# First attention task's maxima computed beside the projection, and small work spread over the first attention slots

## The edit

- The first task's eight row pieces are computed and their maxima taken during projection tiles 11 to 14, two per tile, all in bank 7. GpSimd makes this task's shift once the projection has ended.
- Behind the projection only group 0's second compression product and the transposes of tile 14 come before slot 0. Slots 0 to 4 also hold the last tile's norm and split; its transposes come at slot 5, and go to other banks (2, 6, 7).
- Group 1's first compression product moves from slots 0 and 1 to slots 6 and 7, its later steps to slots 9, 12 and 14 or 15, into bank 2. Silu and the sigmoid of the gates stand together in slot 8; the first gate is waited for at the first turn.
- The first task over group 0's compressed keys may have its rows from slot 5 on instead of 10.
- The compression's norm has small tiles of its own (columns of `xa`) instead of those of the heads' norm.

Core of the diff:

```diff
-COMPRESS_FILL = {0: (0, 1), 1: (2, 3)}
-COMPRESS_OUT, COMPRESS_NEXT, COMPRESS_LAST = 3, 5, 9
+EARLY = 8
+EARLY_TILE = NTILES - 1 - EARLY // 2
+LAST = NTILES - 1
+KEYS_0 = 2
+HEADS_LAST = 5
+COMPRESS_FILL = {6: (0, 1), 7: (2, 3)}
+SECOND_1, VALUES_1, ROOT_1, KEYS_1 = 9, 10, 12, 14
...
-    slots, at = [], 0
+    slots, at = [], EARLY
+    early = [(p,) + pieces[p] for p in range(EARLY)]
     for u in range(len(units) + LAG + 4):
         slot = dict(n=u, pieces=[], unit=None, values=None, turn=None, sum=None, final=None, evacuate=None)
         ahead = units[min(u, len(units) - 1)][0] + MAXIMA - 1
-        while at < len(pieces) and pieces[at][0] <= ahead and (tasks[pieces[at][0]][1] != "cmp" or u > COMPRESS_LAST) and (
+        while at < len(pieces) and pieces[at][0] <= ahead and (tasks[pieces[at][0]][1] != "cmp" or u > KEYS_0 + 2) and (
...
+        def turned_heads(T):
+
+            return (2, 6, 7, P) if T == LAST else (4, 5, 6, 0)
+
+        def compress_bank(g):
+            return 2 if g else 7
...
+            pool.wait_ge(proj_done, NTILES)
+            make_shift(0)
...
-            evacuate_transposes(NTILES - 1)
-
-            act.wait_ge(glog_done, NTILES)
-            for g in range(GROUPS):
-                ins = nc.scalar.activation(glog[g][:, :, :], glog[g][:, :, :], ACT.Sigmoid)
-            ins.then_inc(gate_done, 1)
-            compressed_root(2)
+            projected(LAST)
+            evacuate_transposes(LAST - 1)
+            compressed_root(1)
+            heads_root(LAST)
 
             for slot in slots:
-                if slot["n"] == COMPRESS_OUT - 1:
-                    compressed_silu(1, 3)
-                if slot["n"] == COMPRESS_OUT:
-                    compressed_keys(0, 4)
-                if slot["n"] == COMPRESS_NEXT + 1:
-                    compressed_root(4)
-                if slot["n"] == COMPRESS_LAST:
+                if slot["n"] == 2:
+                    high_heads(LAST)
+                if slot["n"] == KEYS_0 + 1:
+                    compressed_keys(0, 3)
+                if slot["n"] == HEADS_LAST:
+                    evacuate_transposes(LAST)
+                if slot["n"] == SECOND_1 - 1:
+                    compressed_silu(1, 4)
+                    act.wait_ge(glog_done, NTILES)
+                    for g in range(GROUPS):
+                        ins = nc.scalar.activation(glog[g][:, :, :], glog[g][:, :, :], ACT.Sigmoid)
+                    ins.then_inc(gate_done, 1)
+                if slot["n"] == ROOT_1 - 1:
+                    compressed_root(3)
+                if slot["n"] == KEYS_1:
                     compressed_keys(1, 6)
...
+            def row_maximum(at, n, r0, heads, c, w):
+                dve.wait_ge(rows_done, at + 1)
+                after(dve, shift_done, 0, n - MAXIMA + 1)
+                nc.vector.tensor_reduce(nmx[:, n % MAXIMA, c // HALF, r0:r0 + heads],
+                                        bank[:, 7 if at < EARLY else at % 2, 0:heads * w].rearrange("p (r n) -> p r n", r=heads),
+                                        AX, ALU.max, negate=True).then_inc(max_done, 1)
+                if at + 1 == piece_end[n] and n in wide:
+                    dve.wait_ge(max_done, at + 1)
+                    nc.vector.tensor_tensor(nmx[:, n % MAXIMA, 0, :], nmx[:, n % MAXIMA, 0, :],
+                                            nmx[:, n % MAXIMA, 1, :], ALU.min).then_inc(both_done, 1)
...
+                if EARLY_TILE <= T + 1 < LAST:
+                    row_maximum(*early[2 * (T + 1 - EARLY_TILE)])
+                low_heads(T)
+                if EARLY_TILE <= T + 1 < LAST:
+                    row_maximum(*early[2 * (T + 1 - EARLY_TILE) + 1])
...
+            dve.wait_ge(proj_done, NTILES)
+            nc.vector.tensor_scalar(ones[:, :], ident[:, :], 0.0, 1.0, ALU.mult, ALU.add)
+            compressed_pads(0)
             compressed_values(0, 2)
+            heads_squares(LAST)
+            evacuate_keys(LAST - 1)
+            compressed_norm(0, 2)
+            heads_inverse(LAST)
+            heads_normed(LAST)
...
+                for piece in slot["pieces"]:
+                    row_maximum(*piece)
                 if last:
                     low_part(*last)
                 last = slot["unit"]
-                if slot["n"] == 0:
-                    compressed_norm(0, 2)
-                if slot["n"] == COMPRESS_NEXT:
+                if slot["n"] == 2:
+                    low_heads(LAST)
+                if slot["n"] == HEADS_LAST:
+                    evacuate_keys(LAST)
+                    pad_compressed(1, ident)
+                    compressed_pads(1)
+                if slot["n"] == VALUES_1:
                     compressed_values(1, 5)
-                if slot["n"] == COMPRESS_NEXT + 2:
-                    compressed_norm(1, 5, 4)
-                if slot["n"] == 0:
-                    dve.wait_ge(gate_done, 1)
+                if slot["n"] == ROOT_1:
+                    compressed_norm(1, 5, 3)
                 if slot["turn"] is not None:
 
                     n = slot["turn"]
+                    if n == 0:
+                        dve.wait_ge(gate_done, 1)
...
+            def rows(at, n, r0, heads, c, w):
+
+
+                i, kind, k0, keys, blocks, g = tasks[n]
+                if at < EARLY:
+                    b = 7
+                    after(pe, max_done, 0, at)
+                else:
+                    b = at % 2
+                    after(pe, max_done, 0, max(at - 1, EARLY))
+                    if at < EARLY + 2:
+                        pe.wait_ge(pcopy_done, LAST)
...
+                    if EARLY_TILE <= T < LAST and k in (3, 6):
+                        if T == EARLY_TILE and k == 3:
+                            pe.wait_ge(compress_act, 1)
+                        rows(*early[2 * (T - EARLY_TILE) + (k == 6)])
...
-            transposes(NTILES - 2)
-            pe.wait_ge(compress_act, 1)
+            pe.wait_ge(max_done, EARLY)
             compress_second(0)
-            transposes(NTILES - 1)
-
-            def rows(at, n, r0, heads, c, w):
-
-
-                i, kind, k0, keys, blocks, g = tasks[n]
-                after(pe, max_done, 0, at - 1)
-                masks = []
-                if kind == "cmp":
-                    masks.append((0, CW, cmask[:, i, :]))
-                else:
-                    if kind == "win" and i >= WIN // P and c == 0:
-                        masks.append((0, P, wstart[:, :]))
-                    if c + w == keys:
-                        masks.append((w - P, P, tri[:, :]))
-                for r in range(heads):
-                    o = bank[:, at % 2, r * w:(r + 1) * w]
-                    kh = kcAB[g][:, 0, :] if kind == "cmp" else kAB[g][:, 2 * (kind == "win"), k0 + c:k0 + c + w]
-                    ins = nc.tensor.matmul(o, q_tile(g, i)[:, r0 + r, :], kh, start=True, stop=not masks)
-                    for m, (a, mw, mask) in enumerate(masks):
-                        ins = nc.tensor.matmul(o[:, a:a + mw], identb[:, :], mask, start=False, stop=m == len(masks) - 1)
-                ins.then_inc(rows_done, 1)
+            transposes(LAST - 1)
...
-            pe.wait_ge(evq_done, NTILES)
-            pe.wait_ge(evk_done, NTILES)
             for slot in slots:
+                if slot["n"] == 1:
+                    pe.wait_ge(evq_done, LAST)
+                if slot["n"] == KEYS_0:
+                    pe.wait_ge(compress_dve, 2)
+                    compress_turn(0)
+                if slot["n"] == LAG:
+                    pe.wait_ge(evk_done, LAST)
+                if slot["n"] == KEYS_0 + 2:
+                    pe.wait_ge(compress_act, 3)
+                if slot["n"] == HEADS_LAST:
+                    transposes(LAST)
                 if slot["n"] in COMPRESS_FILL:
-                    if slot["n"] == 0:
-                        pe.wait_ge(compress_dve, 2)
+                    pe.wait_ge(evq_done, NTILES)
                     compress_first(1, COMPRESS_FILL[slot["n"]])
-                if slot["n"] == COMPRESS_OUT:
-                    pe.wait_ge(compress_dve, 3)
-                    pe.wait_ge(compress_act, 3)
-                    compress_turn()
-                if slot["n"] == COMPRESS_NEXT:
+                if slot["n"] == SECOND_1:
+                    pe.wait_ge(evk_done, NTILES)
                     pe.wait_ge(compress_act, 4)
                     compress_second(1)
-                if slot["n"] == COMPRESS_LAST:
-                    pe.wait_ge(compress_dve, 5)
-                    compress_turn()
-                if slot["n"] == COMPRESS_LAST + 1:
+                if slot["n"] == ROOT_1 + 1:
+                    pe.wait_ge(compress_dve, 4)
+                    compress_turn(1)
+                if slot["n"] == KEYS_1 + 1:
                     pe.wait_ge(compress_act, 6)
                 for piece in slot["pieces"]:
                     rows(*piece)
+                if slot["n"] == 0:
+                    pe.wait_ge(pcopy_done, NTILES)
```

(159 more changed lines are left out.)

17 lines of the change are left out of this document (6 added, 11 removed).

## The program it belongs to

```python
h = rms_norm(x, norm1_g)
a_b, a_c, a_x, q, kv, nsa_g, pool_in, sgu_in, merge_g = split_columns(h @ w_in)
out_b = nsa_mixer(q, kv, nsa_g, ...)
...
# nsa_mixer: 2 groups of 4 heads of 64; blocks of 32 positions, stride 16: 63 compressed keys
q = rms_norm(q, qk_g[0])
kc = rms_norm(silu(flat(k_c + pe) @ w1[0]) @ w2[0], qk_g[1])
vc = silu(flat(v_c + pe) @ w1[1]) @ w2[1]
o_c = softmax(mask(q @ kc * scale)) @ vc          # compressed
o_s = softmax(mask(q @ rms_norm(k_s) * scale)) @ v_s   # selected
o_w = softmax(mask(q @ rms_norm(k_w) * scale)) @ v_w   # window of 512
gt = sigmoid(gates)
o = gt[0] * o_c + gt[1] * o_s + gt[2] * o_w
```

## The kernel as it stood

| | us |
|---|---|
| median of 3 runs | 2129.2 |
| lowest, highest | 2122.8, 2131.96 |
| the profiled execution | 2122.28 |
| its span | 2120.6 |
| TensorE (PE) busy | 2049.9 (97%) |
| VectorE (DVE) busy | 1176.0 (55%) |
| ScalarE (ACT) busy | 741.3 (35%) |
| GpSimd (POOL) busy | 252.3 (12%) |

### Profiler output for the unedited kernel

The page is one execution under the profiler, slowest core; times in us unless marked ns, Lnnn a source line. Parts: engine busy times, 40 slices in busy tenths (PEclk is TensorE's granted clock), DMA queues, the critical chain, the costliest instruction groups (busy, mean ns, idle before and its releaser), DMA issues.

```text
span 2120.6 us, 26933 instructions
## 1 busy us (share of the span) xinstructions
PE 2049.9 (97%) x9802; PEld 1658.1 (78%) x9802; DVE 1176.0 (55%) x1867; ACT 741.3 (35%) x1207; POOL 252.3 (12%) x210
## 2 busy tenths in 40 slices
PE   7897999999899999999999999998999999999998
PEld 6896666665788888888788888887788888888886
DVE  7855777776222332234533422447877777777777
ACT  4443666666221111122211322324333333333332
POOL 1100133223000000000000000005311111111110
PEclk9997999999999999999999999999999999999999
DMA  6200000000112111111112111502112111221112
GB/s 164 51 1 0 1 1 1 1 1 16 45 45 65 40 45 45 54 55 45 36 55 65 35 50 45 188 1 60 40 50 59 56 43 49 59 59 40 53 56 90
DMA packets 148699, 98.88 MB, mean 47 GB/s; under 512 B 22204, under 2 KB 140174, under 8 KB 148622
## 3 DMA queue, kind: packets, MB, share of 16 engines
q1 hardware_dynamic: 147053, 97.46, 16.0%
q10 hardware_dynamic: 1568, 0.39, 0.1%
HBM read 93.64 MB, written 4.19 MB: 46 GB/s over the span
## 4 chain that ended last, share of the span: by engine, by line
PE 77%; DVE 2%; POOL 1%; issue 0%; ACT 0%; DVEq 0%; ACTq 0%; PEldq 0%; POOLq 0%
PE bank L2114 12%; PE bank L2115 12%; PE bank L2116 12%; PE bank L2267 11%; PE bank L2275 6%; PE bank L2276 6%; PE bank L2277 6%; PE bank L2216 4%; PE bank L2166 1%; PE bank L2164 1%; PE bank L2165 1%; PE bank L2020 1%; PE bank L1999 1%; PE bank L2025 1%; PE bank L2040 1%; PE bank L2042 1%
## 5 line engine op out<-in xcount | busy, mean ns | idle before, releaser
L2114 PE MATMUL bank<-actT_h,ring_h 128*128 128x512 f32 x832 | 325.1, 391 | 3.5 <-DVE ring_l L1491 3.5
L2115 PE MATMUL bank<-actT_l,ring_h 128*128 128x512 f32 x832 | 324.6, 390 | 0.0
L2116 PE MATMUL bank<-actT_h,ring_l 128*128 128x512 f32 x832 | 324.6, 390 | 0.0
L1491 DVE TENSOR_TENSOR ring_l<-raw,ring_h 128x1024 fp32r<-128x1024 f32 x84 | 85.6, 1019 | 355.0 <-ACT ring_h L981 354.7
L1759 DVE TENSOR_TENSOR x<-x,bank 128x1024 f32<-128x1024 f32 x176 | 212.3, 1215 | 39.1 <-PE bank L2267 38.8
L2114 PEld LDWEIGHTS bank<-actT_h,ring_h 128*128 128x128 f32 x832 | 156.8, 188 | 36.6 <-issue 3.9
L2116 PEld LDWEIGHTS bank<-actT_h,ring_l 128*128 128x128 f32 x832 | 156.7, 188 | 33.0
L2115 PEld LDWEIGHTS bank<-actT_l,ring_h 128*128 128x128 f32 x832 | 156.8, 188 | 32.4
L952 ACT ACTIVATE pT<-bank 128x512 f32<-128x512 f32 (+1 forms) x148 | 88.4, 597 | 107.9 <-PE bank L2025 106.0
L2275 PE MATMUL bank<-t_h,block_h 128*128 128x512 f32 x320 | 124.6, 389 | 0.8 <-ACT ffd L1173 0.8
L2277 PE MATMUL bank<-t_h,block_l 128*128 128x512 f32 x320 | 124.5, 389 | 0.0
(11 more groups left out here) (356 smaller groups left out, 4186.3 us busy)
## 6 DMA issues: line engine op xcount, KB each, us to landing
raw<-in_w_in SPq DMA_DIRECT2D x60, 512.0 KB, 3.6
raw<-in_w_up SPq DMA_DIRECT2D x44, 512.0 KB, 4.9
wd_raw<-in_w_down SPq DMA_DIRECT2D x22, 512.0 KB, 3.5
raw<-in_w_branch SPq DMA_DIRECT2D x32, 256.0 KB, 2.9
x_in<-in_x SPq DMA_DIRECT2D x8, 512.0 KB, 4.8
raw<-in_w_o SPq DMA_DIRECT2D x8, 512.0 KB, 3.5
x<-in_x SPq DMA_DIRECT2D x8, 512.0 KB, 10.2
out<-x SPq DMA_DIRECT2D x8, 512.0 KB, 2.6
```

The lines of the kernel that those rows point to most:

```text
L1491: nc.vector.tensor_tensor(dst, src, hi.bitcast(F32), ALU.subtract).then_inc(pl_done, 1)
L2114: nc.tensor.matmul(o, wh(k), ah(k)[:, cols], start=k == 0, stop=False)
L2115: nc.tensor.matmul(o, wh(k), al(k)[:, cols], start=False, stop=False)
L2116: ins = nc.tensor.matmul(o, wl(k), ah(k)[:, cols], start=False, stop=k == k_tiles - 1)
```

## Forecast, written ahead of the run

TensorE was taken as the limit almost everywhere except between projection and attention. Unit 9 coming 20 us earlier, less about 3 us for table loads, gave 17 us off 2129.2, or 2112 us, 80% between 2104 and 2121.

## On the chip

Run time stayed within half a per cent, down by 0.28%.

| | before | changed |
|---|---|---|
| median, us | 2124.72 (20 runs) | 2119.95 (20 runs) |
| lowest to highest, us | 2122.8 to 2131.96 | 2118.32 to 2122.1 |
| the profiled execution, us | 2122.28 | 2119.91 |
| its span, us | 2120.6 | 2118.2 |

The ratio is 0.9972, 95% interval 0.9965 to 0.9979: between the medians the change takes off 4.8 us, where 17 were forecast; the interval is 4.5 to 7.4 us.

What follows compares the result with a forecast made beforehand.

Steps and rivals of the forecast that it cites:

- the scores of unit 9 near 206 us: In the slots after the projection: unit 9's scores start near 206 us, against 226.41 before, 20 us earlier.
- unit 1 was 4.6 us late: Behind the projection: unit 1 was put near 189 us, after VectorE's remaining work and the maxima of pieces 8 and 9.
- 17 were counted: From unit 1 near 189 us to unit 9 near 206, with the last transposes and both compression halves between slots.
- The projection grows by about 2 us: In the projection: the eight early row pieces cost TensorE about 2 us, estimated at full clock, while VectorE has idle time.
- TensorE idles some 6 us for VectorE behind the projection: Behind the projection: VectorE has about 8 us of work before the maxima of pieces 8 and 9; TensorE idles some 6.
- Unit 0 was 3.2 us later than forecast: At the first scores behind the projection: unit 0 was put near 183 us, against 202.07 before.
- Three us go again by table loads: In the slot shared by silu and sigmoid: with the exp table, three loads of 1.28 us cost about 3 us.
- the 6.55 us and 2.83 us waits that the forecast started from: Between projection and attention before: TensorE waits 6.55 us for the last tile's split heads, 2.83 for group 0's compressed root.
- The forecast named the clock only as a danger: First dozen slots: starved pipeline keeps the clock near 0.6 for 30 us more; with projection stalls, 2133 us; slower had 0.04.
- took all the work at the low clock to be slow: Between projection and attention before: the granted clock is 0.67 and 0.57 of full speed, so this work is also slow.

## Review

### Why the prediction was wrong: the waits were replaced, and the slots counted too short

The change gained 4.8 us (2124.72 to 2119.95) where 17 were forecast. It mostly moved work and replaced waits of TensorE by others: between 130 and 255 us TensorE waited 17.7 us before and 13.7 us after. The main cost that an experiment shows is a new wait of 4.23 us in slot 13, for VectorE's norm of group 1's compressed keys: with nothing but those transposes put three slots later, the kernel took 2114.58 us, 5.4 us less than the change and more than the whole gain over again. The forecast's own sum failed earlier, at its step that put the scores of unit 9 near 206 us: they came at 219.96, because unit 1 was 4.6 us late and the slots from there took 26.4 us where 17 were counted, most of it for the compression product that had been moved between them (7.4 us).

The measured 2119.95 us lies inside the stated 2104 to 2121, but that is luck: the forecast was counted down from 2129.2, the median of three runs, which is 4.5 us above that of twenty.

Point by point:

- **The projection grows by about 2 us.** Too small. Tile 10 to tile 15 grew by 5.0 us: 2.27 for ScalarE's silu, since the first early piece takes the bank that silu reads, and 2.7 for eight pieces. The pieces were near the estimate; the wait had no term. With the pieces two steps later in their tiles 1.8 us of it went from the trace, but the time stayed at 2120.18 us, so it is not what the forecast failed by.
- **TensorE idles some 6 us for VectorE behind the projection.** Right: 5.14 us, and 5.99 with no early maxima at all. With the maxima first on VectorE the wait fell to 0.99 us, and 3.06 us came back three units later, for ScalarE; the median was 2.0 us lower, within the noise of its runs.
- **Unit 9's scores near 206 us, 20 us earlier than before.** This is the step that failed: they came at 219.96, 6.5 us earlier. Unit 0 was 3.2 us later than forecast and unit 1 4.6, and from unit 1 to unit 9 26.4 us passed where the sum had 17. The steady pace of units 20 to 40 is (289.46 - 249.32) / 20 = 2.0 us, row pieces included: eight units alone need 16. Group 1's first compression product adds 7.4 us for its 64 matmuls and the last tile's transposes 1.25, which makes 24.7 by this estimate; what is left, 1.7 us, lies with the low clock up to 199 us and is not divided further. The forecast named both moved pieces but held one us for them.
- **The slots before.** The same eight units took 17.8 us before (208.59 to 226.41 us), with 4.3 us of waits in them but with the compression product ahead of them and few row pieces between. The product stood at 190.47 and 203.65 us and took the same 7.4 us, so it was moved, not saved. A lead taken at unit 9 also counts row pieces that before came later: at unit 20 the lead is 4.7 us when both kernels are counted from ScalarE's copy of projection tile 10.
- **Three us go again by table loads.** The size came out by luck: units 9 to 14 took 17.8 us, 2.8 more than before, but not by the three loads that were meant. Those of silu, sigmoid and exp cost TensorE a wait of 1.06 us. The wait that costs, 4.23 us, is that of the transposes, which came one slot behind the norm they need. Another pair of loads, for the norm's root and the exponentials behind it, delays that norm, but that pair was there before too, when the transposes came two slots behind the norm and waited 1.34 us. With the transposes later the same units took 12.5 us with all table loads in place. Since the sum had charged 3 us for these units, this wait explains why the change gained so little, and not the forecast's miss.
- **What each part is worth.** Without the early maxima the kernel took 2123.86 us: they gave 3.9 us of the 4.8, and the spreading of the small work, as it was placed, 0.9 by the medians, with an interval from 0.2 to 4.3. It had taken away the 6.55 us and 2.83 us waits that the forecast started from, and spent nearly all of that on its own.
- **The clock.** After the wait that ended at 192.29 us the granted clock was at the lower level, 0.50 (1.2 GHz), until past 199 us, and again from 234 to 237 us behind the 4.23 us wait. The Trainium skill ("TensorE: Matmul & The Clock Gate", section "Part 1: The HAM clock gate") has the gate throttled by default and released by activity; by that rule a removed wait returns more than itself, and the trace agrees: with the transposes put later, 3.5 us less of waiting shortened the way to unit 20 by 5.0 us. The forecast named the clock only as a danger and had no term for it. It also took all the work at the low clock to be slow. The transposes there were (2.40 us for ten, 1.25 at full clock), but the compression product was not: 3.69 us for half of it at 0.50, 3.68 at 1.00.

With the three edits together (the transposes later, slot 0's maxima first, the early pieces later) TensorE's waits fell to 5.8 us and the time to 2113.5 us, 11.2 us off before. So removing waits makes up 6.5 of the missing 12.2 us. The other 5.7 stay open: 5.8 us of waits are left, and the sum left too little for the slots' own work. How that divides between the pace of the slots and the compression was worked out from rows and not run.

### What to carry to other kernels

When work is moved out of a gap and in between the steps of a pipeline, count the pace of those steps from a steady stretch, add each moved piece at its measured length, and compare at a point behind which both orders have done the same. Then ask of every moved consumer how long its producer's chain on the other engines is at the new place: here one slot behind the norm was a new wait of 4.23 us, and four slots behind there was none and the kernel gained 5.4 us. Where another engine's queue gates a step, look whether the change shortens that queue: VectorE's held TensorE 5.99 us without the early maxima and 5.14 us with them.

### What the runs showed of the hardware that was not expected

- Group 1's first compression product takes as long at half clock as at full: 3.69 and 3.73 us for 32 matmuls of 63 columns at 190.47 and 203.65 us before, where the clock was 0.50, and 3.68 us at 205.09 and 210.76 us after, where it was 1.00. Score matmuls of 512 columns meanwhile follow the clock: they start 0.43 us apart at 197.55 us and 0.24 us at 217.45 us. So these short matmuls lost nothing by standing at the low clock, and moving them to full clock gained nothing.
- A load of ScalarE's tables took 1.28 us each time, and the five between 217 and 229 us in the changed kernel started within 0.02 us of the end of the instruction before (silu ends at 219.21 us, the load starts at 219.22), as these lines of the changed kernel's timeline show:

```profile
217.40 1.28 ACT L892 ACT_TABLE_LOAD   x1
...
218.70 0.51 ACT L892 ACTIVATE h<-bank,cbias 64x63 f32<-64x63 f32 x2
...
219.22 1.28 ACT L971 ACT_TABLE_LOAD   x1
```

The Trainium skill ("ScalarE: Activation LUTs", section "What ACT_TABLE_LOAD costs") gives the same 1283 ns for the load, and a drain of about 1380 ns beside it, 2.66 us for a switch. No such drain stands between these instructions, so here the measured 1.28 us decides.
